# Second token block: VectorE weights the one-hot rows, and adds two gathered rows a batch instead of four

### What does this kernel compute?

```python
def chunk(xc):                       # 128 tokens at a time, two chunks
    ...
    best, pos = lax.top_k(cand, P_TOPK)
    experts = jnp.take_along_axis(cand_idx, pos, axis=-1)
    g = jax.nn.softmax(best, axis=-1).reshape(T, P_HEADS * P_TOPK)
    e = experts.reshape(T, P_HEADS * P_TOPK)
    ue = u[e]
    ve = v[e]                        # T x 128 rows of 2048 f32
    act = jax.nn.gelu(jnp.einsum('ted,td->te', ue, xc).astype(jnp.float32), approximate=False)
    h = (g * act).astype(x.dtype)
    return jnp.einsum('te,ted->td', h, ve)
```

### What was edited?

For the second token block (`t == 1`) ScalarE no longer scales the one-hot rows: VectorE does it, in two products of four rows each with the weights broadcast, right behind the comparison that makes the rows. Beside each of the 16 batches VectorE adds two gathered rows instead of four, and the rows that this leaves over (32 a layer) are added in the loop that follows. GpSimd's order goes with it: a batch's key distances stand behind every second gather, not every fourth, the first of them behind the sixth gather instead of the fourth, and three double steps of the loop are written out. The first block's batches stay as they are.

```diff
@@ constants
+    ROWS_A_BATCH = 2
@@ gather_v (GpSimd)
-                    if spreads and r % VRING == VRING - 1:
-                        b = 2 * half + r // VRING
-
-                        pool.wait_ge(pickT_moved, T * l + 2)
-                        key_distances(b * SPREAD, r // VRING, TB * (T * l + 1) + b, it, 4)
+                    b, odd = divmod(2 * RING * it + RING * half + r - VRING - 1, ROWS_A_BATCH) if spreads else (0, 1)
+                    if not odd and 0 <= b < TB:
+                        if b == 0:
+
+                            pool.wait_ge(pickT_moved, T * l + 2)
+                        key_distances(b * SPREAD, b % 2, TB * (T * l + 1) + b, 0, 0)
@@ GpSimd, first block's gathers
-                with pool.Fori(0, TB // 4) as it:
+                beside = -(-(VRING + ROWS_A_BATCH * TB) // (2 * RING))
+                for it in range(beside):
                     for half in range(2):
                         gather_v(l, 0, half, it, spreads=True)
-                with pool.Fori(TB // 4, TB // 2) as it:
+                with pool.Fori(beside, TB // 2) as it:
@@ weigh_hot (ScalarE)
-                    a.wait_ge(hot1_ready, it * 2 + g0 + b + 1)
-                    for r in range(SPREAD):
+                    if t == 0:
+                        a.wait_ge(hot1_ready, it * 2 + g0 + b + 1)
+                    for r in range(SPREAD if t == 0 else 0):
@@ one_hots (VectorE)
+                if t == 0:
+                    return
+
+                v.wait_ge(hot1_ready, it * stride + g + 1)
+                for half in range(2):
+                    four = onehot[:, buf, 1, 4 * half:4 * half + 4]
+                    weights = pickT[:, 2, bass.ds(it * (stride * SPREAD) + tok + 4 * half, 4)]
+                    v.tensor_tensor(four, four, weights.unsqueeze(2).broadcast_to([P, 4, P]), ALU.mult
+                                    ).then_inc(hot1_weighed, 1)
@@ add_rows (VectorE)
-                    v.wait_ge(vrows_in[r % VRING], it * (16 * stride // VRING) + 16 * ((job + r) // VRING + 1))
+                    slot = (col + r) % VRING
+                    v.wait_ge(vrows_in[slot], it * (16 * stride // VRING) + 16 * ((job + r) // VRING + 1))
@@ VectorE, the stage
                         one_hots(l, 1, half * SPREAD, half, TB * (T * l + 1) + half, it, 2)
-                        add_rows(l, 0, (half + 1) * VRING, VRING, it, 2 * VRING)
-                with v.Fori(0, (PICKS - (TB + 1) * VRING) // VRING) as it:
-                    add_rows(l, 0, (TB + 1) * VRING, VRING, it, VRING)
+                        add_rows(l, 0, VRING + half * ROWS_A_BATCH, ROWS_A_BATCH, it, 2 * ROWS_A_BATCH)
+                begun = VRING + TB * ROWS_A_BATCH
+                with v.Fori(0, (PICKS - begun) // VRING) as it:
+                    add_rows(l, 0, begun, VRING, it, VRING)
```

More of the change, by code:

```diff
@@ L1300, in add_rows @@
                     v.wait_ge(vrow_begun, it * stride + job + r + 1)
-                    v.wait_ge(vrows_in[r % VRING], it * (16 * stride // VRING) + 16 * ((job + r) // VRING + 1))
-                    v.scalar_tensor_tensor(out=acc[:, 0:GROUP], in0=vring[:, r % VRING, 0:GROUP], scalar=weight,
+                    slot = (col + r) % VRING
+                    v.wait_ge(vrows_in[slot], it * (16 * stride // VRING) + 16 * ((job + r) // VRING + 1))
+                    v.scalar_tensor_tensor(out=acc[:, 0:GROUP], in0=vring[:, slot, 0:GROUP], scalar=weight,
                                            in1=acc[:, 0:GROUP], op0=ALU.mult, op1=ALU.add).then_inc(vrow_begun, 1)
                     v.wait_ge(vslot_free, it * stride + job + r + VRING)
-                    v.scalar_tensor_tensor(out=acc[:, GROUP:VG], in0=vring[:, r % VRING, GROUP:VG], scalar=weight,
+                    v.scalar_tensor_tensor(out=acc[:, GROUP:VG], in0=vring[:, slot, GROUP:VG], scalar=weight,
                                            in1=acc[:, GROUP:VG], op0=ALU.mult, op1=ALU.add).then_inc(vslot_free, 1)
```

### What does the profiler show before the change?

One profiled execution on the slowest core, in us unless ns is written; L12 is line 12 of the kernel. 1 busy time (PEld: TensorE's weight loads), 2 busy tenths in 40 slices (PEclk: granted clock), 3 DMA queues, 4 the chain that ended last, 5 costly groups with the idle time before them and its releaser, 6 DMA issues.

```text
span 3846.8 us, 38112 instructions
## 1 busy us (share of the span) xinstructions
PE 2096.5 (54%) x11260; PEld 1873.1 (49%) x11260; DVE 2837.2 (74%) x4002; ACT 792.6 (21%) x1413; POOL 2279.1 (59%) x1378
## 2 busy tenths in 40 slices
PE   7767740001112489998888878620001112499996
PEld 7656740001111478887777767520001112488885
DVE  2664699999998855566355553999999997856556
ACT  3433210002223610000344433200011224600000
POOL 4335777777787743443644446777777787633444
PEclk9888875555555689999899988765555555699998
DMA  5224689998898799999443433889988897799997
GB/s 187 84 85 134 255 310 364 377 366 336 336 360 310 260 338 363 365 380 341 164 130 123 132 121 132 306 314 372 380 356 333 336 365 278 257 363 364 370 365 269
DMA packets 258340, 1094.69 MB, mean 285 GB/s; under 512 B 23616, under 2 KB 24256, under 8 KB 191168
## 3 DMA queue, kind: packets, MB, share of 16 engines
q0 software_dynamic: 147456, 805.37, 54.4%
q1 hardware_dynamic: 108768, 283.14, 21.1%
q10 hardware_dynamic: 2016, 4.93, 0.4%
HBM read 1090.73 MB, written 2.10 MB: 284 GB/s over the span
## 4 chain that ended last, share of the span: by engine, by line
DVE 44%; DMA 22%; issue 12%; PE 11%; POOL 6%; ACT 4%; DVEq 1%; POOLq 0%; ACTq 0%; SPq 0%
DVE ring L1254 24%; DMA vring<-in_peer_v_dram,idxs 19%; PE ps L804 3%; PE ps L805 3%; PE ps L806 3%; ACT w_hi L551 2%; DVE ps L1305 2%; POOL w_lo L422 2%; POOL ring L445 2%; DMA ring<-in_peer_u_dram,idxs 2%; DVE rd L1132 1%; DVE rd L1138 1%; ACT prob L622 1%; POOL vring L474 1%; DVE topi L1196 1%
## 5 line engine op out<-in xcount | busy, mean ns | idle before, releaser
L1254 DVE CUSTOM_DVE_ANT_0 ring<-ring,xt 128x2048 f32<-128x2048 f32 x512 | 1220.6, 2442 | 24.3 <-DMA ring<-in_peer_u_dram,idxs 15.0
L445 POOL DMA_INDIRECT ring<-in_peer_u_dram,idxs x512 | 934.5, 1825 | 358.9 <-DVE act L1254 177.7
L975 PE MATMUL ps<-spread,vblk 128*128 (+1 forms) x4096 | 886.6, 380 | 1.6 <-ACT spread L687 1.3
L474 POOL DMA_INDIRECT vring<-in_peer_v_dram,idxs x512 | 493.5, 964 | 617.8 <-DVE ps L1305 517.2
L422 POOL TENSOR_TENSOR w_lo<-raw,w_hi 128x1536 fp32r<-128x1536 f32 (+1 forms) x132 | 543.1, 4115 | 506.8 <-ACT w_hi L551 489.2
L975 PEld LDWEIGHTS ps<-spread,vblk 128*128 128x128 f32 x4096 | 779.2, 190 | 108.8 <-ACT spread L687 1.9
L1302 DVE SCALAR_TENSOR_TENSOR ps<-vring,act,ps 128x512 f32<-128x512 f32 x512 | 386.3, 754 | 436.1 <-DMA vring<-in_peer_v_dram,idxs 432.1
L960 PE MATMUL ps<-onehot 128*128 128x128 f32 x1024 | 236.9, 425 | 828.7 <-ACT spread L687 734.9
L960 PEld LDWEIGHTS ps<-onehot 128*128 128x128 f32 x1024 | 221.6, 328 | 844.4 <-issue 844.4
L804 PE MATMUL ps<-xT_hi,w_hi 128*128 128x256 f32 x1312 | 405.0, 309 | 126.5 <-POOL w_lo L422 107.4
L1052 DVE TENSOR_TENSOR w_lo<-raw,w_hi 128x512 fp32r<-128x512 f32 x108 | 104.6, 969 | 393.7 <-ACT w_hi L551 393.5
(11 more groups left out here) (156 smaller groups left out, 2619.6 us busy)
## 6 DMA issues: line engine op xcount, KB each, us to landing
vblk<-in_peer_v_dram SPq DMA_DIRECT2D x256, 512.0 KB, 6.7
raw<-in_b_w_qkv_dram SPq DMA_DIRECT2D x48, 1024.0 KB, 5.2
raw<-in_peer_w_q_dram SPq DMA_DIRECT2D x32, 1024.0 KB, 5.2
raw<-in_a_w_qkv_dram SPq DMA_DIRECT2D x20, 1024.0 KB, 5.1
raw<-in_a_w_o_dram SPq DMA_DIRECT2D x16, 1024.0 KB, 5.1
raw<-in_b_w_o_dram SPq DMA_DIRECT2D x16, 1024.0 KB, 5.1
ring<-in_peer_u_dram,idxs POOLq DMA_INDIRECT x512, 9.1
vring<-in_peer_v_dram,idxs POOLq DMA_INDIRECT x512, 6.8
```

The lines of the kernel that those rows point to most:

```text
L445: pool.indirect_dma_start(out=ring[:, r, :], out_offset=None, in_=peer_u.rearrange("l e d -> (l e) d"), in_offset=bass.IndirectOffsetOnAxi ...
L474: pool.indirect_dma_start(out=vring[:, r % VRING, :], out_offset=None, in_=peer_v.rearrange("l e (h d) -> (l e h) d", d=VG), in_offset=bas ...
L975: last = pe.matmul(ps[:, c // 2, (c % 2) * T * P:(c % 2 + 1) * T * P], vblk[:, r, c * P:(c + 1) * P], spread[:, :, at_, :], start=first an ...
L1254: v.tensor_tensor_reduce(ring[:, r, :], ring[:, r, :], xt[:, t, :], 1.0, 0.0, ALU.mult, ALU.add, act8[:, r:r + 1]).then_inc(slot_free, 1)
```

### How long did it take before?

| | before |
|---|---|
| median time | 3854.72 us |
| the profiled execution's own span | 3846.8 us |
| PE busy | 2096.5 us (54%) |
| DVE busy | 2837.2 us (74%) |
| ACT busy | 792.6 us (21%) |
| POOL busy | 2279.1 us (59%) |
| DMA, mean | 285 GB/s, 1094.69 MB |
| chain of waits: DVE line 1254 (dot products with `u`) | 24% |
| chain of waits: DMA into `vring` (gathered rows of `v`) | 19% |

### What happened to the run time?

The kernel now needs 0.75% more time.

The changed kernel takes 3883.16 us (median of four runs, 3880.41 to 3887.41) against 3856.33 us before in the same runs: 27 us slower, ratio 1.0075, 95% interval 1.006 to 1.0089. (The ratio is an estimate over the runs; the two medians alone give 1.0070.

The account below looks back on a forecast made before the run. Two paths bound each layer: TensorE after the spread table, and the gathered rows. TensorE ends 46 us earlier, but 32 leftover rows take 59 us: 13 us longer a layer, 26 us in both, 3881 us, between 3858 and 3901.

Parts of the forecast that it names:

- The time: Whole kernel: 3881 us, between 3858 and 3901, both layers together 26 us longer; chance of slower 0.83.
- The stage: Spread stage: VectorE takes 5.2 us a batch, say 5.4 with waits; sixteen batches and about 5 us make 91 us.
- The earlier start of TensorE: After the spread stage, the table's matmuls on TensorE start, and end, some 46 us earlier in each layer.
- The rows left over: At each layer's end, 32 pushed back rows at an estimated 1.85 us each take 59 us.
- While the table streams, the DMA engines are full, so as many rows pass as before: Table stream: no additional rows pass, so the 32 pushed back are left over when TensorE is done.
- The products: Spread stage, VectorE: two products over the same 1024 elements cost as much as the comparison, 1.22 us a batch.
- The outcome forecast as the strongest rival, a gain of 6 us: Behind the table: rows at 1.33 us, 32 cost 43 us, layers gain 3 us each, 3849 us; no separate chance.

### Why was the prediction right, and where its reasons were not?

The main cause: the change pushes 32 gathered rows a layer behind the stream of the expert table, and there each costs a quarter of the 7.9 us that a slot of the four slot ring needs for its round trip, about 2.0 us. What that adds at the layer's end (61.9 and 58.5 us in the two layers) is more than what the shorter spread stage brings (44.2 and 45.4 us). With only the rows moved, and the weighting left on ScalarE, the kernel took 1.0074 of the time before, against 1.0075 with the whole change. With eight slots instead of four, the same change of split turned from a loss of 27 us into a gain of about 75 us (0.9713 of the time before against 0.9909 with the old split).

- **The time.** Forecast 3881 us, 26 us slower; measured 3883.16 us, 27 us slower. In the two traces the layers lost 30 us.
- **The stage.** The forecast summed VectorE's work per batch to 5.2 us, took 5.4, and got 91 us for the stage. The two products were put at 1.22 us and took 1.38. Measured: 93.2 and 91.3 us, with VectorE busy 90 of 93.2 us in layer 0. Most batches did take 5.27 us. Every fourth took about 6.5, because its comparison met GpSimd's work.
- **The earlier start of TensorE.** 46 us were forecast, 44.2 and 45.4 measured. The stream did not change its length (442.3 and 443.9 us against 444.1 and 442.8).
- **The rows left over.** Forecast: 32 at 1.85 us, 59 us. Measured: 30 more in each layer behind the stream, 61.9 and 58.5 us, 2.06 and 1.95 us each. With 32 rows a layer left out, the stretch behind the stream shrank by 1.97 and 1.95 us for each row fewer. The forecast's price, set a little under the 1.90 us of ten rows at the end of a layer, was 5% to 10% low.
- **The step that failed, though the time came out: "While the table streams, the DMA engines are full, so as many rows pass as before".** The number was right (185 rows against 183, 182 against 180), the reason was not. The DMA share of 0.98 was taken for a full memory path, but the bytes were 370 GB/s, and with eight slots for gathered rows the same stretch moved 410. Four gathers in flight, not the bandwidth, held the rows at 2.4 us each during the stream; with eight they came every 2.04 us. The forecast came out right since the change left the ring as it was; to that extent it was luck. The same reason failed when the ring was made deeper: 36 to 44 us were expected of the eight slots, at a rate that stays at 370 GB/s, and they brought some 134. "Perfetto Trace Analysis" of the Trainium skill, section Roofline, says that a core alone can pull more than its 358 GB/s share, up to about 435 GB/s for its 16 DMA engines; the 370 and the 410 GB/s measured here both agree with it.
- **The products.** The forecast counted them in VectorE's sum and nowhere else. With two rows a batch that is right: moving the weighting to VectorE shortened the stage by 1.2 and 2.7 us. With four rows a batch and the weighting on VectorE the kernel took 3868.89 us against 3847.55, since the stage grew to 145 us and the last rows came 17 and 9 us later. So the two parts of the change don't add: 1.0052 for the products alone and 1.0074 for the moved rows alone, 1.0075 together.
- **The outcome forecast as the strongest rival, a gain of 6 us.** It needed rows at VectorE's speed, 1.33 us, behind the stream. They came at 2.03 and 1.96 us. With the table's traffic gone a gather did land sooner, 5.2 us after its issue instead of 7.1, but a slot's trip fell only to 7.9 us, and four slots at 1.33 us a row would need one of 5.3.

Open: what eight slots would do to rows behind the stream was not tried by itself; with eight slots only two rows are left there (2.9 us in layer 0). That the ring sets the 2.0 us there rests on the waits and the slot's trip; that it set the rows' rate during the stream is shown by the run with eight slots.

### What carries over to other kernels?

Where two paths end together, work moved from a stage onto the second path is paid at the price of the stretch where it ends up; count the rows that pass in each stretch before and after. When a loop over a ring of buffers is slow, divide the trip of one slot by the number of slots, and compare the bytes moved with the highest rate seen anywhere before you call it bandwidth: a DMA share near 1 did not mean here that no more would go through (0.98 at 370 GB/s, while 410 were possible). And try the ring's depth first: here it decided which split was faster.

### What did the runs show of the hardware?

The DMA share is a share of busy time and did not tell how many bytes could still be moved: 0.98 stood beside 370 GB/s, 1.02 beside 405 GB/s (410 in the steady part). "DMA: Bandwidth & Descriptors" of the Trainium skill, section Specifications, gives a fabric ceiling of 435 GB/s; the 410 reached here lie 6% under it.

VectorE and GpSimd got in each other's way. Three lines of one batch of the changed kernel, from its timeline of 1246 to 1250 us (GpSimd's key distances, VectorE's comparison beside them, then a gather that GpSimd issues while the comparison and then a product run):

```profile
1246.07 1.90 POOL L462 TENSOR_TENSOR onehot<-pickT,iota_keys 128x1024 f32<-128x1024 f32 x1
1246.54 2.53 DVE L1292 TENSOR_TENSOR onehot<-pickT,iota_keys 128x1024 f32<-128x1024 f32 x1
...
1248.13 1.76 POOL L475 DMA_INDIRECT vring<-in_peer_v_dram,idxs  x1 [0.16 <-issue]
```

The comparison takes 1.22 us alone (all 16 in this stage of the kernel before: 1215 to 1226 ns), but 2.53 when it starts under GpSimd's: that one ends at 1247.97, and the comparison 1.10 us later. With the rows moved alone all 16 comparisons met GpSimd (2.05 to 3.56 us, median 2.65), which took back about what leaving out the products had freed on VectorE. "SBUF — State Buffer" of the Trainium skill, section "SBUF: two separate sides", tells of an exclusive lock on a port pair that these two engines share, held for a whole instruction; the comparison behind GpSimd's end agrees with that.

GpSimd's issue of a gather stretched too. In this stage of the changed kernel 12 of its 34 issues began under a comparison, and each took 1.76 or 1.77 us and ended 0.82 or 0.83 us after the comparison did. The six that met neither a comparison nor a product took 0.93 or 0.94 us.
